# Fixed paddings in place of computed ones between the SBUF tiles of a ten-stage transformer kernel

## The edit

The helper `moving_at` is removed. Ahead of `xhi` a constant 448 bytes stands in its place; 32 bytes are put ahead of `hhi`; ahead of `yhi` stand 64 bytes; ahead of `lg` nothing. No instruction, wait or shape is changed.

```diff
-    def moving_at():
-        at[0] += (stationary_at[0] + 448 - at[0]) % 512
     with ctx:
         raw = sb("raw", [P, NSLOT, CH])
-        stationary_at = [at[0]]
         whi = sb("whi", [P, NSLOT, CH], F32R)
         wlo = sb("wlo", [P, NSLOT, CH], F32R)
         h = sb("h", [P, KT, T])
-        moving_at()
+        at[0] += 448
         xhi = sb("xhi", [P, KT, T], F32R)
         xlo = sb("xlo", [P, KT, T], F32R)
         gs = sb("gs", [P, 2, T])
         us = sb("us", [P, 2, T])
+        at[0] += 32
         hid_at = at[0]
         hhi = sb("hhi", [P, 2, 2, T], F32R)
         hlo = sb("hlo", [P, 2, 2, T], F32R)
...
         at[0] = base_r
-        moving_at()
+        at[0] += 64
         yhi = sb("yhi", [P, KT, T], F32R)
         ylo = sb("ylo", [P, KT, T], F32R)
...
-        moving_at()
         lg_at = at[0]
         lg = [sb(f"lg{b}", [P, TT, T]) for b in range(2)]
```

## The program it belongs to

```python
def first_block(x, ...):
    h = x
    for layer in range(2):
        h = h + 0.5 * swiglu(rms_norm(h, g), w_gate, w_up, w_down)      # 1024 -> 2816 -> 1024
        hn = rms_norm(h, mix_norm[layer])
        h = h + (s5_mixer(hn, ...) if layer == 0 else moba_mixer(hn, ...))
        h = h + 0.5 * swiglu(rms_norm(h, g), w_gate, w_up, w_down)
    return h

def second_block(x, ...):
    h = x
    for layer in range(2):
        hn = rms_norm_2(h, norm_mix_g[layer])
        h = h + (grouped and dilated attention if layer == 0 else mla attention)(hn) @ w_out
        hn = rms_norm_2(h, norm_mlp_g[layer])
        h = h + jnp.square(jax.nn.relu(hn @ mlp_w1[layer])) @ mlp_w2[layer]   # 1024 -> 4096 -> 1024
    return rms_norm_2(h, final_norm_g)
```

## Where the time went without the edit

| | |
|---|---|
| median of 3 executions | 1701.55 us (1695.47 to 1703.97) |
| profiled execution, time / span | 1695.47 us / 1693.7 us |
| granted TensorE clock, mean | 0.963 |
| PE (matmul) busy | 1587.8 us (94%), 13068 instructions |
| PEld (weight load) busy | 1517.4 us (90%) |
| DVE busy | 1087.2 us (64%) |
| ACT busy | 761.3 us (45%) |
| POOL busy | 459.8 us (27%) |
| read from HBM | 263.70 MB, 156 GB/s over the span |

### Its profile

One profiled execution on the slowest core, in us unless ns is written; L12 is line 12 of the kernel. 1 busy time (PEld: TensorE's weight loads), 2 busy tenths in 40 slices (PEclk: granted clock), 3 DMA queues, 4 the chain that ended last, 5 costly groups with the idle time before them and its releaser, 6 DMA issues.

```text
span 1693.7 us, 31473 instructions
## 1 busy us (share of the span) xinstructions
PE 1587.8 (94%) x13068; PEld 1517.4 (90%) x13068; DVE 1087.2 (64%) x1067; ACT 761.3 (45%) x995; POOL 459.8 (27%) x413
## 2 busy tenths in 40 slices
PE   5979997799999999999799999889999997999997
PEld 5979996699999999998789999775999996699997
DVE  7798769866565765564556656535665565466665
ACT  5424450155443544356455434545533445654342
POOL 6999527610000100027430000735100012610000
PEclk8989997799999999999899999988999998999999
DMA  6535540055555565544335565350455552045552
GB/s 223 197 131 196 203 150 1 1 175 199 192 180 199 178 210 181 205 159 150 124 126 194 180 200 188 119 176 1 150 199 186 183 176 100 19 156 199 198 198 75
DMA packets 39012, 265.74 MB, mean 157 GB/s; under 512 B 4352, under 2 KB 6400, under 8 KB 7328
## 3 DMA queue, kind: packets, MB, share of 16 engines
q1 hardware_dynamic: 37808, 261.41, 45.0%
q0 software_dynamic: 1136, 3.38, 0.7%
HBM read 263.70 MB, written 1.06 MB: 156 GB/s over the span
## 4 chain that ended last, share of the span: by engine, by line
PE 77%; DVE 11%; POOL 6%; issue 3%; ACT 2%; DMA 0%; DVEq 0%; SPq 0%; POOLq 0%; ACTq 0%
PE ps L541 71%; DVE gst L1457 2%; PE ps L831 2%; PE ps L821 2%; POOL tsq L286 2%; DVE wlo L1277 1%; PE ps L809 1%; DVE xlo L1283 1%; DVE tk L1507 1%; POOL trr L379 1%; DVE h L1293 1%; DVE t L1431 1%; DVE t L1432 1%; DMA h<-in_xT 0%; POOL pm L405 0%
## 5 line engine op out<-in xcount | busy, mean ns | idle before, releaser
L1277 DVE TENSOR_TENSOR wlo<-raw,whi 128x2048 fp32r<-128x2048 f32 x246 | 599.0, 2440 | 255.2 <-ACT whi L971 254.9
L541 PE MATMUL ps<-xhi,whi 128*128 128x256 f32 x2048 | 573.4, 280 | 29.7 <-DVE wlo L1277 16.9
L971 ACT CAST whi<-raw 128x2048 fp32r<-128x2048 f32 x246 | 469.5, 1913 | 237.6 <-PE ps L541 237.4
L541 PE MATMUL ps<-xlo,whi 128*128 128x256 f32 x2048 | 570.4, 279 | 0.0
L541 PE MATMUL ps<-xhi,wlo 128*128 128x256 f32 x2048 | 570.3, 278 | 0.0
L541 PEld LDWEIGHTS ps<-xhi,whi 128*128 128x128 f32 x2048 | 388.8, 190 | 34.3 <-DVE wlo L1277 18.0
L541 PEld LDWEIGHTS ps<-xlo,whi 128*128 128x128 f32 x2048 | 388.4, 190 | 0.1
L541 PEld LDWEIGHTS ps<-xhi,wlo 128*128 128x128 f32 x2048 | 387.8, 189 | 0.0
L541 PE MATMUL ps<-hhi,whi 128*128 128x256 f32 x1216 | 337.2, 277 | 0.2
L541 PE MATMUL ps<-hlo,whi 128*128 128x256 f32 x1216 | 336.9, 277 | 0.0
L541 PE MATMUL ps<-hhi,wlo 128*128 128x256 f32 x1216 | 336.9, 277 | 0.0
(11 more groups left out here) (235 smaller groups left out, 2066.7 us busy)
## 6 DMA issues: line engine op xcount, KB each, us to landing
raw<-in_wstream SPq DMA_DIRECT2D x247, 1024.0 KB, 4.9
h<-in_xT SPq DMA_DIRECT2D x1, 1024.0 KB, 8.0
out_hT<-h SPq DMA_DIRECT2D x2, 512.0 KB, 3.0
biasA<-bias_rows POOLq DMA_DIRECT2D x5, 192.0 KB, 3.6
biasB<-bias_rows POOLq DMA_DIRECT2D x3, 192.0 KB, 4.3
braw<-in_s5b POOLq DMA_DIRECT2D x1, 512.0 KB, 4.0
CL<-in_s5c POOLq DMA_DIRECT2D x4, 128.0 KB, 4.4
tg<-in_tgain POOLq DMA_DIRECT2D x1, 384.0 KB, 3.6
```

Source lines behind the costliest of these rows:

```text
L541: return pe.matmul(o, l, r, start=first, stop=last, skip_group_check=True)
L971: act.copy(whi[:, slot, :], raw[:, slot, :]).then_inc(S("whi_ready"), 1)
L1277: dve.tensor_tensor(wlo[:, slot, :], raw[:, slot, :], whi[:, slot, :], ALU.subtract)\
```

## Forecast, written ahead of the run

TensorE, busy for 94% of the span, was taken to bound the kernel. Losses of 5.5 us on hidden and 1.2 us on y matmuls summed to +7 us, giving 1708 us, range 1689 to 1724.

## Measured

Run time went up by 0.62%.

The kernel took 1709.49 us (1708.88 to 1711.49) after the change against 1701.55 us (1695.47 to 1704.51) before, medians of five executions each. The ratio is 1.0062, with a 95% interval from 1.0046 to 1.0078: slower by 0.6%. The profiled execution after has a span of 1707.7 us, 14.0 us more than the one before.

What follows compares the result with a forecast made beforehand.

Steps and rivals of the forecast that it cites:

- Main cause: Whole kernel: TensorE, busy 94% of the span, bounds it; moving hidden and y start addresses costs +7 us.
- The evidence: Feed-forward matmuls every 113.3 ns against 117.6 ns in the token-major projection: 4.3 ns read as the size of an address effect.
- roles or loop order: Other possible causes named for the 4.3 ns between feed-forward and token-major projection matmuls; no chance given.
- The term per matmul: Hidden and y matmuls lose 1.5 ns each: 5.5 us on 3648 hidden ones, 1.2 us on 768 y ones.
- The full 4.3 ns: Case in which hidden and y matmuls both lose all 4.3 ns: 19 us more, 1721 us.
- The strongest other side: Hidden matmuls: 32 below saves 3 ns against 64 below, 11 us less, 1690 us; faster by over 0.5% had 0.24.

## Review

### Why the direction and size came out right, and which steps were off

**Main cause: right, but on evidence that did not show it.** The prediction said that TensorE's matmuls bound the kernel (busy 94% of the span) and that their spacing, from the start of one to the start of the next, depends on how far the moving tile's address lies from the stationary tile's, modulo 512 bytes, so that moving the hidden and y tiles (`hhi`, `hlo` and `yhi`, `ylo`) would cost time. That is what happened. The change puts the hidden tiles 32 bytes below the stationary ones instead of 64; 3648 hidden matmuls then follow each other every 118.2 ns instead of 114.3 on average (113.3 in an undisturbed stage). With that move alone the kernel took 1705.99 us against 1696.2, a ratio of 1.0054 where the whole change has 1.0062. With every tile moved by 32 bytes, distances kept, it took 1696.7 us, ratio 1.0001: it is the distance, not the address. And y matmuls put at the hidden tiles' new distance took the hidden tiles' new spacing, 118.3 ns. No run moved the stationary tiles alone; that they are the other end of the distance is inferred from moving the hidden, the y and the x tiles each by themselves.

**The evidence: misread.** The forecast took the size of the effect from one comparison: 113.3 ns in a feed-forward stage, where the moving tile lies 64 bytes below the stationary one, against 117.6 ns in a token-major projection, where the weights move, 64 above. This 4.3 ns is not the price of a distance, and not of roles or loop order either, which the prediction had named as other causes. Both layouts have both values in the same trace. The block of the token-major projection after the one that was read takes 5.10 us for 45 intervals, 113.3 ns each, from 778.54 to 783.64 us; and x and hidden matmuls 64 below have 117.8 ns in the first MLP stage. In the kernel with the hidden tiles at distance 0, 397 of 961 distances between such token-major matmuls are of the fast kind, though their tiles stayed where they were. So the trace before held no price for a distance at all, and that the direction came out as forecast is in good part luck.

**The term per matmul: mis-sized.** The forecast took 1.5 ns on the hidden and y matmuls, "less than half" of the 4.3 ns. Measured are 3.9 ns on the hidden ones (14.3 us, not 5.5) and 6.4 ns on the y ones, from 113.6 to 119.9 (4.9 us, not 1.2), together 19.2 us. No row asked for the halving. The full 4.3 ns would have given 19 us, but that is a coincidence, since it measured something else and the two new distances cost differently. (A smaller slip: the x matmuls, said to be over half, are 6144 of 13068, 47%.)

**Why the time still came out at 1709 and not at 1721 (1701.5 + 19.2): luck, from two things that the forecast did not have.** The 11.3 us between the 19.2 and the 7.9 us by which the medians differ are made up of two parts: the profiled execution before, at 1695.47 us, lies 6.1 us under its kernel's median, and the two profiled spans differ by 14.0 us, 5.2 less than the spacing says.

First, one layout with the moving tile 64 bytes below has two spacings, 113.3 and 117.8 ns, and once a feed-forward or MLP stage is under way it keeps the one that it has. A feed-forward piece of 1356 matmuls takes 153.98 us or 159.98 us; in the profile before, the first MLP stage was a slow one (1677 matmuls in 197.81 us; 191.37 us when fast). After the change the hidden matmuls always take 118.2 ns, but the x matmuls between them have about 113.5 to 114.3 in every stage once it is under way, and the piece takes 157.06 us: 3.1 us more than the fast one, 2.9 us *less* than the slow one. So the change loses in fast stages and gives part back in slow ones; the first MLP got 1.2 us shorter. A kernel before whose median execution has about one slow stage more than the profiled one, at some 6 us each, fits the 6.1 us; this was not followed run by run. The timeline of the kernel after shows it in the fourth feed-forward stage (start us, us, instruction, first matmul of each block):

```profile
910.18 0.38 PE L536 MATMUL ps<-hhi,whi 128*128 128x256 f32 x1
...
915.95 0.29 PE L536 MATMUL ps<-xhi,whi 128*128 128x256 f32 x1
...
927.26 0.28 PE L536 MATMUL ps<-hhi,whi 128*128 128x256 f32 x1
...
932.94 0.28 PE L536 MATMUL ps<-xhi,whi 128*128 128x256 f32 x1
...
943.86 0.28 PE L536 MATMUL ps<-hhi,whi 128*128 128x256 f32 x1
```

Ninety-six x matmuls lie between 915.95 and 927.26: 11.31 us, 117.8 ns each, the slow value. Then come 48 hidden ones at 118.3 ns, and the next 96 x matmuls, from 932.94 to 943.86, take 10.92 us, 113.7 ns each. In the kernel before, profiled a second time, a slow stage has no such return: 96 x matmuls from 410.18 to 421.48 take 11.30 us and stay so to the end of the stage, while in the next stage they take 10.88.

```profile
410.18 0.28 PE L541 MATMUL ps<-xhi,whi 128*128 128x256 f32 x1
...
421.48 0.28 PE L541 MATMUL ps<-hhi,whi 128*128 128x256 f32 x1
...
599.62 0.28 PE L541 MATMUL ps<-xhi,whi 128*128 128x256 f32 x1
...
610.50 0.28 PE L541 MATMUL ps<-hhi,whi 128*128 128x256 f32 x1
```

The chance part also stood in the trace before, unread: the two MLP pieces of the chain, 118.0 ns per matmul in one (197.81 us for 1677) and 114.1 in the other (195.46 us for 1713), were not compared, nor were neighbouring blocks of the token-major projection.

Second, two of the three attention stages, where waits count as well as TensorE, came out 3.3 us shorter each in the profile after, and the third 1.5 us longer; this makes up most of what lies between the 19.2 us and the 14.0 us by which the two spans differ. An example: from the end of the fourth feed-forward run's long piece to the output projection, the stage of grouped and dilated attention took 132.4 us before and 129.1 after. That need not be the change's doing: the unchanged kernel, profiled twice, has 132.4 and 127.7 us there, at a granted clock of 0.90 and 0.93. The windows view (length; busy us of PE, PEld, DVE, ACT and POOL; granted clock; DMA share; GB/s), of the kernel before, first profile:

```profile
1055.50:1187.90 132.40, 118.31 (x716) 93.92 (x714) 61.63 (x99) 69.41 (x180) 65.97 (x73) 0.90 0.30 100
```

and of its second profile:

```profile
1062.40:1190.10 127.70, 113.40 (x716) 91.59 (x714) 61.79 (x99) 69.39 (x180) 65.95 (x73) 0.93 0.31 104
```

**The strongest other side: wrong.** It was that 64 below is not the best distance and 32 below would save 3 ns. Of the distances that were run, 32 below gives 118.2 to 118.3 ns, 0 gives 119.6, 160 below gives 119.9, and only 64 below, 192 below and, with the weights moving, 64 above reached 113.3 to 113.7 ns at all, all three with 117.8 as their second value. None was faster.

**The spread.** On one chip 26 executions of the kernel before lie between 1689.62 and 1707.73 us; the 16 on record of the kernel after lie between 1708.88 and 1713.73; with the hidden tiles at distance 0 they lie between 1710.72 and 1713.38. The four profiles with x and hidden tiles both 64 below show 6 slow stages of 24; the three with the hidden tiles at 32 below or 0 show none of 18 in which x stays slow. At about 6 us for each slow feed-forward run that fits the spread (the y matmuls, too, were slow in three of their four stages in the second profile of the kernel before and in none in the first), but this sum was not followed run by run. What decides between the two spacings stays open; in the first MLP stage of the profile before the switch from 113.4 to 117.8 ns falls where six matmuls of other kinds stand between two x blocks (1212.88 to 1214.46 us). Also open is why x blocks beside hidden ones at 32 below or 0 went fast while with x moved to 160 below two stages kept their hidden matmuls at 117.8 ns.

**The fastest spacing, and where the two tiles meet.** By the Trainium skill, "TensorE: Matmul & The Clock Gate", section "Back-to-back issue gap", the gap of an isolated matmul at full clock is N / 2.4 + 2.5 ns, by which an estimate for 256 columns is 109.2 ns. Here the fastest sustained spacing, with a weight load for each matmul, is 113.3 ns, and it depends on the addresses. The Trainium skill, "SBUF — State Buffer", section "A bandwidth-pool intuition that's wrong (but worth ruling out)", gives weight loads a second independent read port. The runs show that the moving tile's distance from the stationary one changes the spacing by up to 6.6 ns all the same, and they do not show at which point the two meet. The same page's section "Operand start alignment" asks of a start address only a multiple of the element size. Every layout here keeps to that, and still their spacings differ; odd multiples of 32 bytes by themselves cost nothing, at a ratio of 1.0001.

### What to carry to other kernels

In a stream of weight loads and 256-column fp32r matmuls, look at the start addresses of moving and stationary tile modulo 512 bytes before believing in a fixed cost per matmul: a 32-byte pad cost 0.5% here. Size such a step by the spacing between starts in the timeline, block by block. Before two blocks that differ in layout are used as a price, compare blocks that do not differ: here neighbours with the same layout ran at 113.3 and 117.8 ns, so a gap of 4.3 ns between two layouts said nothing until it held in every block. Where equal instructions run at two speeds, a single profile of before and after compares luck as well as layout; move one tile by itself and look whether its spacing is new in every stage.

### What the runs showed of the hardware that was not expected

- The spacing of 256-column fp32r matmuls at full clock (2.4 GHz) by distance of the moving from the stationary tile, modulo 512: 64 below 113.3 or 117.8 ns; 192 below 113.7 or 117.8; 64 above (the weights moving) 113.3 or 117.8; 32 below 118.2; equal 119.6; 160 below 119.9.
- The choice between 113.3 and 117.8 ns differs from execution to execution and from stage to stage. In the feed-forward stages it held for a piece of some 160 us: 153.98 or 159.98 us for the same 1356 matmuls. In a token-major projection it changed from one block to the next: 45 intervals in 5.29 us, then 45 in 5.10 us.
- Moving only xhi and xlo to 160 below put their matmuls from 114.2 to 119.9 ns and left hidden ones at 113.7 in four stages of six.
